# A larger expert-weight ring, laid out first in first out, and a one-product row gather in a mixture-of-experts decoder

### What is the reference?

```python
def moe_swiglu(x, w_router, w_gu, w_down):          # x: 256 x 1024
    logits = xt @ w_router
    top_vals, top_idx = lax.top_k(logits, TOP_K)     # 2 of 8
    gates = jax.nn.softmax(top_vals, axis=-1)
    combine = jnp.sum(one_hot(top_idx) * gates[..., None], axis=1)
    for e in range(N_EXPERTS):
        g, u = split(xt @ w_gu[e])                   # 1024 x 5632
        y = y + combine[:, e:e+1] * ((silu(g) * u) @ w_down[e])   # 2816 x 1024
```

### Which lines change?

The ring has 38 pieces, and every unit is placed directly behind the one loaded before it, with a wrap at the end; a plan made when the program is built gives each unit its place and the count of used units that it has to wait for. Nineteen units are loaded before TensorE has used one. The rest of the first expert's own units is queued ahead of the wait for `order_done`. The rows are kept once in float32 (`hs`), `pick` is float32, and a gather is one product instead of two. Space for this comes from buffers that share memory: `e_h` is gone (the product is written over `e_silu`, so Silu now waits for the transposition before it), `ye_high` and `ye_low` lie over `junk` and `pT`, `slot_no` has one row instead of three, and the buffers of the last gate lie in the ring.

```diff
+WUNITS = 38
+def turn_plan():
+    units = gu(0, 0) + gu(0, 1)
+    for n in range(E - 1):
+        units += down(n, 0) + gu(n, 2) + down(n, 1) + gu(n + 1, 0) + down(n, 2) + gu(n + 1, 1)
+    n = E - 1
+    units += down(n, 0) + gu(n, 2) + [("gate", u) for u in range(4)] + down(n, 1) + down(n, 2)
+    holder = [0] * (2 * WUNITS)
+    at, used = 4, 0
+    for u in units:
+        size = 3 if u[1:3] == ("gu", 2) else 4
+        if at + size > 2 * WUNITS:
+            at = 0
+        kept = u[0] == "gate"
+        used += 0 if kept else 1
+        start[u], need[u] = 512 * at, max(holder[at:at + size])
+        holder[at:at + size] = [used + E * EUNITS if kept else used] * size
+        at += size
...
-        for k in range(1, KD):
-            sp_.wait_ge(*released(*order[44 + k]))
-            expert_dma(sp_, "lead", "gu", 1, k, FIRST)
+        for k in range(KD - 1):
+            sp_.wait_ge(*released(*order[45 + k]))
+            expert_dma(sp_, "lead", "gu", 0, k, FIRST, 0)
         sp_.wait_ge(zm_done, G)
-        for k in (3, 4):
-            expert_dma(sp_, "lead", "gu", 0, k, FIRST)
+        expert_dma(sp_, "lead", "gu", 1, 3, FIRST, 0)
+        sp_.wait_ge(att_done, 3)
+        expert_dma(sp_, "lead", "gu", 1, 6, FIRST, 0)
+        sp_.wait_ge(oB_ready, 3)
+        expert_dma(sp_, "body", "down", 0, 0, FIRST, 0)
+        sp_.wait_ge(sum_ready, G)
+        expert_dma(sp_, "lead", "gu", 1, 2, FIRST, 0)
         sp_.wait_ge(oB_ready, G)
-        for k in (5, 6, 7):
-            expert_dma(sp_, "lead", "gu", 0, k, FIRST)
+        for k in (4, 5, 7):
+            expert_dma(sp_, "lead", "gu", 1, k, FIRST, 0)
         sp_.wait_ge(o_b_ready, NT)
-        for k in range(3):
-            expert_dma(sp_, "lead", "gu", 0, k, FIRST)
-        expert_dma(sp_, "lead", "gu", 1, 0, FIRST)
+        expert_dma(sp_, "lead", "gu", 0, KD - 1, FIRST, 0)
+        for k in (0, 1):
+            expert_dma(sp_, "lead", "gu", 1, k, FIRST, 0)
+        for u in (1, 2):
+            expert_dma(sp_, "body", "down", 0, u, FIRST, 0)
         e = FIRST
+        own = BODY.index(("gu", 0, 0))
         for n in range(E - 1):
+            loads(BODY[3 if n == 0 else 0:own], n, e)
             if n == 0:
                 sp_.wait_ge(order_done, 1)
             after = sp_.value_load(expert_at[0:1, n + 1:n + 2], min_val=0, max_val=E - 1)
-            loads("body", BODY, n, lambda i: after if BODY[i][0] == "gu" and BODY[i][1] < 2 else e, "body")
+            for unit_ in BODY[own:]:
+                if unit_[0] == "gu":
+                    loads([unit_], n + 1, after)
+                else:
+                    loads([unit_], n, e)
...
         def silu(g, n, kind, nb):
             used(kind, "gu", g, n - 1 if kind == "body" and g < 2 else n)
+            if not (g == 0 and isinstance(n, int) and n == 0):
+                act.wait_ge(e_turned, n * 3 + g)
...
-            dve.tensor_tensor(by_tile(e_h, g, nb), by_tile(e_silu, g, nb), ps[:, 0:nb, c:2 * c], ALU.mult).then_inc(e_act_done, 1)
+            dve.tensor_tensor(by_tile(e_silu, g, nb), by_tile(e_silu, g, nb), ps[:, 0:nb, c:2 * c], ALU.mult).then_inc(e_act_done, 1)
...
-                for i, rows_ in enumerate((hs_high, hs_low)):
-                    for t in range(NT):
-                        ins = pe.matmul(o, rows_[:, t, cols], pick[:, t, :, 64:64 + SLOTS], start=(i == 0 and t == 0), stop=(i == 1 and t == NT - 1))
+                for t in range(NT):
+                    ins = pe.matmul(o, hs[:, t, cols], pick[:, t, :, 64:64 + SLOTS], start=(t == 0), stop=(t == NT - 1))
```

More of the change, by code:

```diff
@@ L56 @@
 EUNITS = 35
+WUNITS = 38
+GATE_RAW, GATE_HIGH = 24, 8
+HNT_AT = 42752
 SLOT = 2048
@@ L102, in expert_plan @@
     place.update({("lead", "gu", 1, k): 2048 * k for k in range(KD)})
[L103 to L113, removed]
+    place.update({("alone", "down", 0, u): 1024 * 16 + 2048 * u for u in range(4)})
+    place.update({("alone", "gu", 2, k): 1024 * 24 + 1536 * k if k < 6 else 1536 * (k - 6) for k in range(KD)})
@@ L115, in expert_plan @@
+    place.update({("alone", "down", 1, u): 1024 * 3 + 2048 * u for u in range(4)})
+    place.update({("alone", "down", 2, u): 1024 * 27 + 2048 * u for u in range(3)})
     free = {"lead": [0] * len(lead)}
-    free["body"] = [1, 2, 3, 4, 5, 5, 6, 7, 8, 8, 9, 10, *range(11, 15), *range(15, 23), 24, 25, 26, *range(28, 36)]
-    free["alone"] = [*free["body"][:16], 24, 25, 26]
-    free["end"] = [*free["body"][:12], 15, 16, 17, 18, 19, 20, 21]
+    free["alone"] = [1, 2, 3, 4, 5, 5, 6, 7, 8, 8, 9, 10, *range(11, 15), 24, 25, 26]
@@ L119, in expert_plan, with gu, down @@
     return lead, body, alone, place, free
+def turn_plan():
+    def gu(n, g):
+        return [(n, "gu", g, k) for k in range(KD)]
+    def down(n, g):
+        return [(n, "down", g, u) for u in range(GROUPS[g][1] // 2)]
+    units = gu(0, 0) + gu(0, 1)
[4 more added lines that the diff above has]
+    holder = [0] * (2 * WUNITS)
+    start, need = {}, {}
+    at, used = 4, 0
[8 more added lines that the diff above has]
+        at += size
+    for k in range(KD):
+        at = 2 * GATE_HIGH + 2 * k
+        need["high", k] = max(holder[at:at + 2])
+    return start, need
@@ L124, in build @@
     LEAD, BODY, ALONE, home, place_free = expert_plan()
+    turn_start, turn_need = turn_plan()
     DENSE_UNITS = 3 * NG
     place = {k: i for i, k in enumerate(order)}
-    unit_no = {k: (i + 8) % 16 if i < 16 else i for i, k in enumerate(LEAD + ALONE)}
+    unit_no = {k: (i + 1) % 18 if i < 18 else i for i, k in enumerate(LEAD + ALONE)}
     es = ExitStack()
@@ L140, in build @@
     h = sb("h", [P, NT, D])
[L141 to L147, removed]
+    hs = sb("hs", [P, NT, D])
+    outer = ExitStack()
+    junk = sb("junk", [P, D], F32, outer)
+    pT = sb("pT", [P, 2, 2, T], F32, outer)
+    outer.close()
+    ye_high = sb("ye_high", [P, 2, 512], F32R)
+    ye_low = sb("ye_low", [P, 2, 512], F32R)
     ident = sb("ident", [P, P])
@@ L150, in build @@
     ones = sb("ones", [P, P])
-    slot_no = sb("slot_no", [P, 3, 2 * P])
+    slot_no = sb("slot_no", [P, 2 * P])
     earlier = sb("earlier", [P, E, E])
@@ L157, in build @@
     gainT = sb("gainT", [P, NGAIN])
-    pT = sb("pT", [P, 2, 2, T])
     wr = sb("wr", [P, KD, E])
@@ L163, in build @@
     newton = sb("newton", [P, HA])
+    above = ExitStack()
+    sb("below_hnT", [P, HNT_AT], F32, above)
+    hnT = sb("hnT", [P, KD, T], F32, above)
+    above.close()
     before_experts = ExitStack()
@@ L203, in build @@
     numbers = ExitStack()
-    slot_no_i = sb("slot_no_i", [P, 3, 2 * P], I32, numbers)
+    slot_no_i = sb("slot_no_i", [P, 2 * P], I32, numbers)
     k_squares = sb("k_squares", [P, HA * NOPE], F32, numbers)
@@ L240, in build @@
     moe = ExitStack()
-    wring = sb("wring", [P, 33 * 1024], F32, moe)
+    rounded = ExitStack()
+    wring_r = sb("wring_r", [P, WUNITS * 1024], F32R, rounded)
+    rounded.close()
+    wring = sb("wring", [P, WUNITS * 1024], F32, moe)
     route = ExitStack()
@@ L254, in build @@
     turn_slot = sb("turn_slot", [P, NT, E], F32, route)
[L255 to L262, removed]
+    over_slot = sb("over_slot", [P, 2, NT, E], F32, route)
     by_rank = ExitStack()
@@ L271, in build, with in_ring @@
     by_rank.close()
-    ye_low = sb("ye_low", [P, 2, 512], F32R, route)
+    ehT = sb("ehT", [P, 6 * P], F32, route)
     up1 = sb("up1", [P, 2, D], F32, route)
+    xg = sb("xg", [P, 2, KD, SLOTS], F32, route)
+    pick = sb("pick", [P, NT, 2, 2 * P], F32, route)
+    pickT = sb("pickT", [P, 2, T], F32R, route)
+    e_silu = sb("e_silu", [P, 6 * P], F32, route)
     route.close()
[L275 to L279, removed]
-    moe.close()
[L282 to L287, removed]
+    moe.close()
+    def in_ring(buf, first, rows_):
+        return buf[:, 1024 * first:1024 * first + 2048 * rows_ // 2].rearrange("p (k n) -> p k n", k=rows_)
+    gate_low, gate_high = in_ring(wring_r, GATE_RAW, KD), in_ring(wring_r, GATE_HIGH, KD)
+    sig1 = in_ring(wring, 0, NT)
+    x_high, x_low = (wring_r[:, 1024 * u:1024 * (u + 2)].rearrange("p (k n) -> p k n", k=KD) for u in (2, 4))
     x_in = [sem(f"x_in{t}") for t in range(NT)]
@@ L364, in expert_landed, with unit_at, expert_dma @@
         eng.wait_ge(landed[i], front + 16 * (n + 1) if isinstance(n, int) else n * 16 + (front + 16))
-    def unit_at(kind, name, g, i):
-        start = home[kind, name, g, i]
+    def unit_at(kind, name, g, i, n_):
+        start = turn_start[n_, name, g, i] if isinstance(n_, int) else home[kind, name, g, i]
         n = 1024 if name == "down" else P * GROUPS[g][1]
         return wring[:, start:start + 2 * n].rearrange("p (s n) -> p s n", s=2)
-    def expert_dma(sp_, kind, name, g, i, e):
+    def expert_dma(sp_, kind, name, g, i, e, n_):
         f0 = GROUPS[g][0]
@@ L379, in expert_dma @@
             src = rows(w, f0 + 2 * i, f0 + 2 * i + 2)
-        sp_.dma_start(unit_at(kind, name, g, i), src).then_inc(landed[unit_no[name, g, i]], 16)
```

(77 more changed lines are left out.)

### What does the profiler show before the change?

One profiled execution on the slowest core, in us unless ns is written; L12 is line 12 of the kernel. 1 busy time (PEld: TensorE's weight loads), 2 busy tenths in 40 slices (PEclk: granted clock), 3 DMA queues, 4 the chain that ended last, 5 costly groups with the idle time before them and its releaser, 6 DMA issues.

```text
span 1134.4 us, 19504 instructions
## 1 busy us (share of the span) xinstructions
PE 1080.0 (95%) x8647; PEld 569.2 (50%) x8648; DVE 316.8 (28%) x523; ACT 223.3 (20%) x324; POOL 9.5 (1%) x53
## 2 busy tenths in 40 slices
PE   7889999999899899999999999999999999999768
PEld 5556999999688545344332343333333333343116
DVE  4655544444543425101100210100111002001133
ACT  3363444443522513000000000000000000000123
POOL 3000000000000000000000000000000000000000
PEclk9979999999999999999999999999999999999989
DMA  9805666555312533999999999999999999999961
GB/s 334 309 1 174 220 190 196 179 188 191 111 76 75 194 140 149 398 402 349 415 420 420 417 420 419 417 420 419 417 419 420 417 419 419 417 420 419 412 255 39
DMA packets 114018, 343.51 MB, mean 303 GB/s; under 512 B 7757, under 2 KB 30858, under 8 KB 113930
## 3 DMA queue, kind: packets, MB, share of 16 engines
q1 hardware_dynamic: 113930, 342.22, 77.0%
HBM read 341.15 MB, written 1.05 MB: 302 GB/s over the span
## 4 chain that ended last, share of the span: by engine, by line
PE 87%; DVE 4%; DMA 3%; SPq 3%; ACT 1%; issue 1%; DVEq 0%; ACTq 0%
PE ps L1958 33%; PE ps L1979 12%; PE ps L1666 7%; PE ps L1667 6%; PE ps L1668 6%; PE ps L1984 4%; PE ps L1636 4%; SPq L380 3%; PE ps L1815 2%; DMA wring<-in_w_exp_down 2%; DMA wring<-in_w_exp_gu 2%; PE ps L1937 1%; PE ps L1997 1%; PE ps L1527 1%; PE ps L1797 1%; PE ps L1740 1%
## 5 line engine op out<-in xcount | busy, mean ns | idle before, releaser
L1958 PE MATMUL ps<-wring,xg 128*32 128x512 f32 (+1 forms) x4032 | 405.6, 557 | 4.2 <-DMA wring<-in_w_exp_gu 2.8
L1958 PEld LDWEIGHTS ps<-wring,xg 128*32 128x32 f32 x4032 | 131.2, 110 | 265.9 <-issue 256.8
L1979 PE MATMUL ps<-wring,ehT 128*32 128x512 f32 x1408 | 166.8, 600 | 13.1 <-DMA wring<-in_w_exp_down 12.2
L1367 DVE TENSOR_TENSOR e_h<-e_silu,ps 128x768 f32<-128x768 f32 (+3 forms) x24 | 19.1, 796 | 342.6 <-ACT e_silu L832 342.6
L832 ACT ACTIVATE e_silu<-ps 128x768 f32<-128x768 f32 (+3 forms) x24 | 16.4, 685 | 481.6 <-PE ps L1958 481.6
L1979 PEld LDWEIGHTS ps<-wring,ehT 128*32 128x32 f32 x1408 | 44.5, 111 | 113.7 <-issue 92.5
L1666 PE MATMUL ps<-dn_high,w_high 128*128 128x256 f32 x352 | 99.7, 283 | 0.0
L1668 PE MATMUL ps<-dn_high,w_low 128*128 128x256 f32 x352 | 99.6, 283 | 0.0
L1667 PE MATMUL ps<-dn_low,w_high 128*128 128x256 f32 x352 | 99.6, 283 | 0.0
L1121 DVE TENSOR_TENSOR w_low<-ring,w_high 128x2048 fp32r<-128x2048 f32 x36 | 82.3, 2292 | 60.1 <-ACT w_high L709 60.1
L709 ACT CAST w_high<-ring 128x2048 fp32r<-128x2048 f32 x36 | 68.3, 1905 | 30.3 <-PE ps L1668 30.3
(11 more groups left out here) (300 smaller groups left out, 928.1 us busy)
## 6 DMA issues: line engine op xcount, KB each, us to landing
wring<-in_w_exp_gu SPq DMA_DIRECT2D x128, 1024.0 KB, 17.7
wring<-in_w_exp_down SPq DMA_DIRECT2D x88, 1024.0 KB, 17.5
wring<-in_w_exp_gu SPq DMA_DIRECT2D x64, 768.0 KB, 14.9
ring<-in_w_ffn_gu SPq DMA_DIRECT2D x44, 512.0 KB, 5.1
ring<-in_w_ffn_down SPq DMA_DIRECT2D x11, 1024.0 KB, 4.9
ring<-in_w_ple_gate SPq DMA_DIRECT2D x4, 1024.0 KB, 4.9
ring<-in_w_q_b SPq DMA_DIRECT2D x4, 1024.0 KB, 4.7
ring<-in_w_o_b SPq DMA_DIRECT2D x4, 1024.0 KB, 4.9
```

The lines of the kernel that those rows point to most:

```text
L1958: ins = pe.matmul(ps[32 * j:32 * j + 32, b, 0:2 * chunk_cols(g)], xg[:, member(n), k, 32 * b:32 * b + 32], cols[:, :, :, j, :], start=(k = ...
L1979: ins = pe.matmul(ps[32 * q:32 * q + 32, 3, :], turned(g, 2 * u + r, b, nb), w[:, r, half * 512:(half + 1) * 512], start=(g == 0 and u == ...
```

### How long did it take before?

| | |
|---|---|
| time, median of 3 | 1136.0 us (1134.01 to 1136.42) |
| profiled execution: its time / its span | 1136.86 us / 1134.4 us |
| TensorE matmul busy (PE) | 1080.0 us, 95% |
| VectorE / ScalarE busy | 316.8 us, 28% / 223.3 us, 20% |
| DMA, mean over the span | 303 GB/s, 343.51 MB |
| chain of waits, by engine | PE 87%, DVE 4%, DMA 3%, SPq 3% |

### Faster or slower?

Faster: a run takes 0.62% less time than it did.

The changed kernel took 1128.1 us (median of 6 runs, 1125.7 to 1130.7) against 1135.8 us of the kernel before: ratio 0.9938, 95% interval 0.9922 to 0.9954, so about 7 us faster. The profiled execution has a span of 1126.6 us.

The account below looks back on a forecast made before the run. The prediction took the expert-weight stream as the bound, with TensorE close behind. Up to 24.7 us given back by an earlier start, less some 3 us for a full ring, made about 22 us off 1136: 1114 us, range 1104 to 1125.

Parts of the forecast that it names:

- the direction: Whole kernel: faster than the 1136 us before, chance 0.94; same 0.02, slower 0.04.
- the stream of weights sets the end: Expert stage from about 460 us: bound by expert weights at 418 GB/s, DMA share 1.03 at 600 to 650 us.
- The tail behind the last weights: End of the kernel, after the last weights: it stays as it was; no size given.
- The step that failed: Stream at 420 to 460 and 520 to 540 us: earlier start gives back up to 24.7 us, less some 3 us.
- took off 3 us for a full ring: Weight stream: a full ring ties it to TensorE, a little slower in a three-tile expert; some 3 us off the gain.
- A second step that failed: Paired gathers on TensorE, 10.3 + 9.3 us: one float32 product taken at half, so 8 to 10 us go.
- TensorE would come 22 to 25 us earlier: TensorE in the expert stage: cheaper gathers and less waiting bring it some 22 to 25 us earlier, not stopping the stream's gain.
- 12.2 us of waiting: TensorE near the end of the expert stage: its 12.2 us wait for down-projection weights counted towards coming earlier.
- the wait for the low part of the rows: TensorE at the gathers: this wait goes with the single float32 product; no size given.
- The feared loss: Seven expert changes: single queue waits for late-freed slots, about 4 us each, 28 us, ending near 1142 us; slower 0.04.

### Why was the prediction right in direction and wrong in mechanism and size?

The main cause of the outcome: the gain is the size of the ring. The weight stream is the limit of the expert stage. From about 460 to 535 us the ring is full, and each load waits for TensorE to free a slot; from then on the stream runs at 418 GB/s without a stop to its end, 35 us before the end of the kernel. Five more pieces of 0.5 MB put the stream 6.3 us ahead when it leaves that state, and its end came 7.8 us earlier, as the time did (1128.1 against 1135.8 us); 1.2 us of that lie within the scatter of the moment at which the expert stage starts. With four of the pieces taken away again the kernel lost 4.2 us; with all the early loads held back, but the ring left large, it took 1129.3 us and kept the gain.

- Right: the direction, and that the stream of weights sets the end while TensorE runs close behind it. The tail behind the last weights stayed at 35 us. The direction is in part luck: the prediction counted the larger ring only as room for an earlier start, and that start was worth about 0.5 us, inside the noise; the gain came from the ring's size later on.
- The step that failed: the prediction took all the missing transfer time of 420 to 460 us and 520 to 540 us, 24.7 us against 418 GB/s, as time that an earlier start gives back, and took off 3 us for a full ring. From 420 to 440 us the missing time was 7.3 us before and 7.2 us after, and from 440 to 540 us 18.6 and 17.9 us. The start was earlier, but then the ring was full, and the stream fell to the pace of TensorE (380 to 393 GB/s from 460 to 520 us). The stop at 440 to 460 us was a lack of orders, but the ring was full soon behind it, so what an earlier start gave back there was lost again: with all early loads held back the rate there was 199 GB/s in place of 256, and the time the same within 0.5 us. The dip at 520 to 540 us was no lack of orders to load: there TensorE frees slots slowly, as the paired gathers take part of its time (with cheaper gathers the rate there rose from 308 to 370 GB/s), and in the kernel before loads were landing 6.9 us after their issue, against 17.9 us from 540 to 600 us, when a row of them is under way. That could have been read before: a short time from issue to landing, beside SyncE's wait for a slot, means a full ring, and an earlier start gives back no transfer time that is missing in or ahead of that state.
- A second step that failed: one float32 product was priced as half of two float32r products. A quarter of a paired gather went from 1.07 to 1.50 us, so the three paired gathers cost TensorE some 5 us more (18.0 in place of 12.8 us) and not 8 to 10 us less. The price it halved, 10.3 + 9.3 us of busy time, was itself too large: it counts the overlap of neighbouring records twice. The trace of before held the price: sixteen records of the attention's float32 products of 512 columns, eight products, take 6.87 us, 0.86 us each, while a float32r product of 512 columns takes 0.23 us in the last gate. The Trainium skill, "FP8 and Floating Point Precision", section "TensorE Precision Notes", says that true FP32 takes four passes through the array; the ratio of 0.86 to 0.23 us, 3.7, agrees roughly. At the 192 columns of the gathers the ratio is smaller, 2.8 (1.50 us for four float32 products, 1.07 us for eight float32r products).
- What this second miss cost: while the ring is full, TensorE's pace is the stream's, so there a dearer gather counts. With the first gathers made cheaper (their low part left out, 5.4 us less work by estimate) the kernel gained 4.3 us, an amount with some 3 us of noise; with the later gathers made cheaper by some 9 us it moved by 1.5 us, inside the overlap of the intervals, and TensorE waited longer at the end. So, by estimate, the dearer gathers cost about 1.7 us (4 x 0.43) of the outcome, and most of the rest is hidden.
- The prediction also said that TensorE would come 22 to 25 us earlier and so not stop the stream's gain. Its priced terms, 8 to 10 us of gathers and 12.2 us of waiting, add up to 20 to 22 us; the wait for the low part of the rows, which it named without a price, was 1.2 us in the chain of waits before. Measured, TensorE's wait for the last weights fell by 4.2 us only (12.2 to 8.0 us), the gathers got dearer, and while the ring was full TensorE did stop the gain.
- The feared loss, a wait of some 4 us for a slot at each of the seven changes of expert, 28 us in all, didn't show behind the first change: the stream kept 416 to 420 GB/s in every window from 540 to 1075 us.

The Trainium skill, "DMA: Bandwidth & Descriptors", section "Specifications", gives 435 GB/s as the ceiling of the fabric; the steady 418 to 420 GB/s of this trace lie just under it. By that ceiling at most 4% more rate could be had (an estimate from the page's figure).

### What carries over to other kernels?

Before a gap in a stream of loads is counted as a gain, see why it is there: missing orders are given back by an earlier start, but only if the ring isn't full later on (here it was, and the start was worth nothing clear of noise); a full ring gives way only to more ring or a faster consumer at that moment. For a stream that later runs at its full rate, find the last moment at which the ring is full: the end is that moment plus what is left at the full rate, so each added megabyte is worth its transfer time, and work of the consumer counts before that moment and little after it (here 9 us less of it later on moved the time by 1.5 us, inside the noise), even where the consumer reads as fully busy. Price a change of type by two rows of the same width, not by the number of products.

### What did the runs show of the hardware?

A float32 product appears in the records as two instructions: the paired gathers keep 96 records of 192 columns with half as many products, at 339 ns in the mean against 296 and 275 ns for float32r. In the place of eight float32r products (1.07 us) four float32 products took 1.50 us.

The clock of TensorE can differ at the end of otherwise like executions, and that changes the time behind the last weights. In one execution with the first gathers made cheaper TensorE stood 6.2 us from 1050 to 1075 us; from 1095 to 1100 us the granted clock was 0.50, and the first products of the last gate took 0.43 us each in place of 0.23 us at 1.00; the time behind the last weights was 37.1 us in place of 35.0. What lowered the clock isn't shown.
